# Twelve buffers instead of six for the sample states on the first-half cores

### What does this kernel compute?

```python
h = rmsnorm(x)
qa, ka, va, gdown, ga, qb, kb, vb, gb, mg = split(h @ w_in)
# sample tokens, each with its own state S (dk x 256) for each of 4 + 4 heads
S_new = exp(g) * S + k^T v      # GLA: decay per key dimension; retention: one fixed gamma per head
o = q @ S_new
m = sigmoid(gate_a) * (norm(o_a) * silu(ga)) @ w_gla_up + sigmoid(gate_b) * (norm(o_b) * silu(gb)) @ w_ret_up
x = x + m @ w_out
x = x + (silu(h2 @ w_gate) * (h2 @ w_up)) @ w_down      # h2 = rmsnorm(x)
return rmsnorm(x), new states
```

### What does the change do?

The first-half cores get twelve state buffers. The six new ones lie in a part of SBUF that these cores use only later, for the first gates of the merge (`GATE[2]` and `GATE[3]`) and for its result; the gate copies that write there wait until the stores from the six new buffers have landed. For steps up to 175 a state goes to buffer g modulo 12, for the last unit (176 to 191) to g modulo 6. Six loads are issued ahead of the first step, as before. After each store, up to two loads are issued, each when its buffer was last held by step g-2 or an earlier one; the waits ahead of a load are those of before. In steady state that is one load for each step, ten steps ahead of its use instead of four. The second-half cores have no sample states and run as before.

```diff
-        self.n_sbuf = 6 if ns else 0
+        self.n_sbuf = 12 if ns else 0
...
-        O_S0 += [] if PRE else [room(2048) for i in range(2)]
+        O_S0 += [] if PRE else [room(2048) for i in range(2)] + [O_HTP + 16 * T_OWN + 2048 * i for i in range(6)]
...
-        def uses(j):
-            return len(range(j, g0[8], n_buf))
+        buf_of = [g % 12 if g < g0[7] else g % 6 for g in range(g0[8])]
+
+        def nth_use(g):
+            return buf_of[:g + 1].count(buf_of[g])
+
+        def held_before(g):
+
+            return max([x for x in range(g) if buf_of[x] == buf_of[g]], default=-1)
...
                     w.wait_ge(x3_done, N_X3[("x3", 6, 8)] + 1)
+                    if it[1] >= 2 and NS:
+                        for j in range(6, 12):
+                            w.wait_ge(sn_out[j], 16 * buf_of.count(j))
...
-            for g in range(n_buf):
+            loaded = 6 if NS else 0
+            for g in range(loaded):
                 load_states(g)
             for it in ITEMS:
                 if it[0] == "smp" and it[2] < n_smp(R, it[1]):
                     g = g0[it[1]] + it[2]
                     w.wait_ge(sn_ready, g + 1)
-                    sp.dma_start(out=sample_states(g, gs, rs), in_=S0[g % n_buf]).then_inc(sn_out[g % n_buf], 16)
-                    past = g - 2
-                    if past >= 0 and past + n_buf < g0[8]:
-                        w.wait_ge(sn_out[past % n_buf], 16 * (past // n_buf + 1))
-                        w.wait_ge(snb_ready, past + 1)
-                        load_states(past + n_buf)
+                    sp.dma_start(out=sample_states(g, gs, rs), in_=S0[buf_of[g]]).then_inc(sn_out[buf_of[g]], 16)
+                    for _ in range(2):
+                        if loaded < g0[8] and held_before(loaded) <= g - 2:
+                            past = held_before(loaded)
+                            if past >= 0:
+                                w.wait_ge(sn_out[buf_of[past]], 16 * nth_use(past))
+                                w.wait_ge(snb_ready, past + 1)
+                            load_states(loaded)
+                            loaded += 1
```

More of the change, by code:

```diff
@@ L407, in build_program @@
     cso_in = sem("cso_in"); csp_in = sem("csp_in")
-    s0_in = [sem("s0_in%d" % i) for i in range(6)]
-    sn_out = [sem("sn_out%d" % i) for i in range(6)]
+    s0_in = [sem("s0_in%d" % i) for i in range(12)]
+    sn_out = [sem("sn_out%d" % i) for i in range(12)]
     state_out = sem("state_out"); y_out = sem("y_out")
@@ L949, in step @@
                     w.wait_ge(os_done, g - 1)
-                    act.activation(out=SNB[g % 2], in_=S0[g % n_buf], func=AF.Copy).then_inc(snb_ready, 1)
+                    act.activation(out=SNB[g % 2], in_=S0[buf_of[g]], func=AF.Copy).then_inc(snb_ready, 1)
             w.wait_ge(consts_ready, 1)
@@ L1053, in scalar @@
                             for j in range(n_buf):
-                                w.wait_ge(sn_out[j], 16 * uses(j))
+                                w.wait_ge(sn_out[j], 16 * buf_of.count(j))
                         act.activation(out=MGT[4 * (z % 2) + x][:, 0:n], in_=o, func=AF.Sigmoid).then_inc(emptied[gt.bank[key]], 1)
@@ L1296, in step @@
                     w.wait_ge(outer_done, g + 1)
-                    w.wait_ge(s0_in[g % n_buf], 16 * (g // n_buf + 1))
+                    w.wait_ge(s0_in[buf_of[g]], 16 * nth_use(g))
                     if br:
-                        dve.scalar_tensor_tensor(out=S0[g % n_buf], in0=S0[g % n_buf], scalar=GAMMA[h], in1=ps[7][:, 0:512], op0=ALU.mult, op1=ALU.add).then_inc(sn_ready, 1)
+                        dve.scalar_tensor_tensor(out=S0[buf_of[g]], in0=S0[buf_of[g]], scalar=GAMMA[h], in1=ps[7][:, 0:512], op0=ALU.mult, op1=ALU.add).then_inc(sn_ready, 1)
                     else:
                         for x in range(2):
-                            ins = dve.scalar_tensor_tensor(out=S0[g % n_buf][:, x * 256:(x + 1) * 256], in0=S0[g % n_buf][:, x * 256:(x + 1) * 256],
+                            ins = dve.scalar_tensor_tensor(out=S0[buf_of[g]][:, x * 256:(x + 1) * 256], in0=S0[buf_of[g]][:, x * 256:(x + 1) * 256],
                                                            scalar=EGS[h % 2][:, 2 * j + x:2 * j + x + 1], in1=ps[7][:, x * 256:(x + 1) * 256], op0=ALU.mult, op1=ALU.add)
@@ L1501, in load_states @@
             def load_states(g):
-                sp.dma_start(out=S0[g % n_buf], in_=sample_states(g, sg, sr)).then_inc(s0_in[g % n_buf], 16)
+                sp.dma_start(out=S0[buf_of[g]], in_=sample_states(g, sg, sr)).then_inc(s0_in[buf_of[g]], 16)
             sp.dma_start(out=CST[:, 0:C_CM], in_=cst[:, 0:C_CM]).then_inc(const_in, 16)
```

### Where does the old version spend its time?

One profiled execution on the slowest core, in us unless ns is written; L12 is line 12 of the kernel. 1 busy time (PEld: TensorE's weight loads), 2 busy tenths in 40 slices (PEclk: granted clock), 3 DMA queues, 4 the chain that ended last, 5 costly groups with the idle time before them and its releaser, 6 DMA issues.

```text
span 2241.7 us, 38589 instructions; the slowest of 8 cores (2185.8 to 2241.7 us)
## 1 busy us (share of the span) xinstructions
PE 2039.8 (91%) x14032; PEld 1364.3 (61%) x14032; DVE 796.2 (36%) x1862; ACT 526.4 (23%) x1150; POOL 89.7 (4%) x161
## 2 busy tenths in 40 slices
PE   4887878777888899999999999999999999999996
PEld 3564645555666665666666566666666666666655
DVE  5446464655554544222224611221113111311147
ACT  3142323344554442111112200000000000000045
POOL 2000000000000000000000000000000000000000
PEclk8998989999999999999999999999999999999998
DMA  8385666766666564354564343443334432443254
GB/s 228 78 218 169 190 187 170 207 167 191 176 169 167 149 156 81 78 113 91 99 143 76 57 76 57 78 87 60 75 71 84 76 76 51 91 77 72 51 95 156
DMA packets 87246, 262.91 MB, mean 117 GB/s; under 512 B 9184, under 2 KB 15600, under 8 KB 74096
## 3 DMA queue, kind: packets, MB, share of 16 engines
q0 software_dynamic: 21488, 132.21, 33.0%
q1 hardware_dynamic: 65568, 128.17, 17.3%
HBM read 333.56 MB, written 58.98 MB: 175 GB/s over the span
## 4 chain that ended last, share of the span: by engine, by line
PE 83%; DVE 8%; issue 3%; DMA 3%; ACT 2%; DVEq 0%; ACTq 0%; POOLq 0%; SPq 0%; POOL 0%
PE ps L601 51%; PE ps L813 19%; PE ps L800 5%; PE ps L624 3%; PE ps L736 2%; DMA arena<-sr 1%; DVE arena L1299 1%; DVE arena L1118 1%; DMA arena<-w_rec 1%; PE ps L747 1%; DVE arena L1391 1%; DVE arena L1155 0%; DVE arena L1212 0%; DVE arena L1302 0%; ACT arena L901 0%
## 5 line engine op out<-in xcount | busy, mean ns | idle before, releaser
L601 PE MATMUL ps<-arena 128*128 128x352 bf16 x7728 | 1204.0, 316 | 8.4 <-DMA arena<-w_rec 7.1
L601 PEld LDWEIGHTS ps<-arena 128*128 128x128 bf16 x7728 | 761.3, 99 | 412.7 <-issue 11.0
L813 PE MATMUL ps<-arena 128*128 128x352 bf16 (+3 forms) x2880 | 432.0, 313 | 5.6 <-DVE arena L1412 4.0
L813 PEld LDWEIGHTS ps<-arena 128*128 128x128 bf16 x2880 | 281.2, 98 | 157.4 <-issue 8.9
L1412 DVE TENSOR_TENSOR arena<-arena,ps 128x352 bf16<-128x352 f32 x132 | 68.7, 521 | 545.7 <-PE ps L601 545.7
L1092 ACT ACTIVATE arena<-ps 128x352 f32<-128x352 f32 x132 | 61.2, 464 | 795.9 <-PE ps L601 795.9
L1373 DVE TENSOR_TENSOR arena<-arena,ps 128x352 f32<-128x352 f32 (+3 forms) x240 | 125.0, 521 | 259.9 <-PE ps L813 259.8
L736 PE MATMUL ps<-arena 128*128 128x256 bf16 x384 | 75.3, 279 | 93.7 <-DVE arena L1299 86.0
L624 PE MATMUL ps<-arena 128*128 128x256 bf16 (+1 forms) x1152 | 148.8, 286 | 0.0
L950 ACT ACTIVATE arena<-arena 128x512 bf16<-128x512 f32 x192 | 119.1, 623 | 59.9 <-DVE arena L1299 55.0
L624 PEld LDWEIGHTS ps<-arena 128*128 128x128 bf16 (+1 forms) x1152 | 116.1, 102 | 21.0 <-issue 1.8
(11 more groups left out here) (106 smaller groups left out, 981.3 us busy)
## 6 DMA issues: line engine op xcount, KB each, us to landing
arena<-sr SPq DMA_DIRECT2D x128, 256.0 KB, 3.8
rs<-arena SPq DMA_DIRECT2D x128, 256.0 KB, 3.4
arena<-w_rec POOLq DMA_DIRECT2D x28, 1024.0 KB, 9.5
arena<-w_fd POOLq DMA_DIRECT2D x32, 704.0 KB, 7.2
arena<-w_fg POOLq DMA_DIRECT2D x20, 1024.0 KB, 7.8
arena<-w_fu POOLq DMA_DIRECT2D x20, 1024.0 KB, 10.1
arena<-sg SPq DMA_DIRECT2D x64, 256.0 KB, 3.4
gs<-arena SPq DMA_DIRECT2D x64, 256.0 KB, 3.3
```

The costliest lines, as they stand in the source:

```text
L601: ins = pe.matmul(o, lhsT=wv[:, kt, c0:c0 + m], rhs=h[:, kt, :], start=kt == 0, stop=kt == KT - 1)
L813: ins = pe.matmul(o, lhsT=wv[:, kt, (nt % 2) * 128:(nt % 2) * 128 + 128], rhs=MT[:, kt, t0:t1], start=kt == 0, stop=kt == nk - 1)
```

### How fast was the old version?

| what | us |
|---|---|
| time before, median of 3 runs | 2239.25 (2237.26 to 2241.78) |
| time of the profiled execution | 2243.25 |
| its span, slowest core (6) | 2241.7 |
| spans of the first-half cores 0, 2, 4, 6 | 2232.2, 2231.3, 2239.2, 2241.7 |
| spans of the second-half cores 1, 3, 5, 7 | 2186.7, 2188.3, 2186.5, 2185.8 |
| TensorE busy on core 6 | 2039.8 (91%) |
| VectorE busy on core 6 | 796.2 (36%) |
| ScalarE busy on core 6 | 526.4 (23%) |

### Did it help?

The edit saved 0.59% of the run time.

The changed kernel takes 2227.61 us (median of 6 runs) against 2239.07 us for the kernel before (6 runs): the ratio is 0.9941, with a 95% interval of 0.9921 to 0.9961, which is 9 to 18 us less. One of the six runs, 2377.71 us, was disturbed on one die; such runs, here and in the experiments, are left out of the ratios and of the means over runs, though not of the medians (without this one the median is 2226.64). The time lies 0.9 us from the forecast of 2228.5.

What follows compares the result with a forecast made beforehand. First-half cores, streaming retention states, were taken to set the time. Idle time of 7.6 us and clock of 7.5 us made an upper sum of 15 us, of which 11 was taken: 2228.5 us, within 2220 to 2239.

Steps and rivals of the forecast that it cites:

- Only the late loads are removed: First-half cores' retention steps: twelve buffers end three late-load waits of VectorE, 9.6 us together; traffic, work and round trips stay.
- Some 3.0 of 3.8 us come back: At the 3.80 us wait, ScalarE's head scale allows a start 3.0 us earlier; by that share three waits give 7.6 us.
- The clock behind the waits: TensorE's matmuls behind each late-load wait run at a lowered clock; ending this gives some 2.5 us each, 7.5 for three.
- the upper sum: Idle time and clock gains at the three late-load waits of the first-half cores taken together, 15 us.
- The first reason: At the three waits a shorter gap stays (table load and head scale), behind which the clock may still fall.
- the case that it stood for: The remaining gap stays long enough for the clock to fall; only 3 to 4 us gained; likelier than 2246 us.
- The second reason: Once the first-half cores' late-load waits end, the nearest other chain is soon the longer one; no separate size.
- The GLA steps give nothing: The GLA steps show no such late-load wait and should give nothing.
- The other side: Two loads a step at the start meet a weight transfer, TensorE waits, clock falls: about 2246 us; slower had 0.05.

### Why was the prediction right?

The main cause of the measured outcome: before the change the state loads of the tenth sample step of the first three retention units (steps 9, 41 and 73) landed after VectorE needed them on each first-half core, as they were in flight beside a transfer of 1 MB of weights (11.4 us to landing on core 6 at step 41, with a usual 3.8). Each held VectorE and then TensorE, and behind TensorE's gaps its granted clock fell (0.86 to 0.92 over the eight steps around each place, 1.00 after the change). With loads issued ten steps ahead none is late, and the kernel takes 0.9941 of its former time (interval 0.9921 to 0.9961), 2227.61 us against 2239.07. The runs told of below were made beside other runs of the kernel before, with a median of 2241.91 us.

1. *Only the late loads are removed, 9.6 us of VectorE's waits; round trips stay.* Right. VectorE's wait for retention states, 8.7 to 9.6 us before, is gone on all four first-half cores (cores 0, 2 and 4 had also waited, for 0.7 to 1.1 us, at one or two further steps), while TensorE's waits for the state update went only from 86.0 to 80.0 us. That it is the lead, not the number of buffers, was measured: with twelve buffers and the old lead of four steps VectorE waited 6.5 to 10.6 us again and the kernel took 2238.70 us; with twelve buffers and a lead of six steps it took 2225.61.

2. *Some 3.0 of 3.8 us come back, 7.6 us for three waits, since ScalarE's head scale is the next thing to wait for.* Right in kind, a little high: on core 6 the idle part that came back is 2.1, 2.8 and 1.7 us (how much more the start of the update had moved forward at step 10 than at step 8, 42 than 40, 74 than 72), 6.6 in all. At step 41 VectorE now shows the wait of 0.97 us for that head scale, as expected.

3. *The clock behind the waits gives some 2.5 us each, 7.5 us.* Right. On core 6 it gave 2.7, 2.8 and 1.7 us, 7.1 in all. The group of sixteen matmuls behind step 41 went from 3.62 to 1.91 us, and the stretch after the gap from a granted 0.62 to 1.00. The ratio of 1.9 is close to the 2 between the two levels, 2.4 and 1.2 GHz. By the Trainium skill ("TensorE: Matmul & The Clock Gate", "HAM oscillation") a wait for DMA can drop the clock, so that the next work starts cold; the trace agrees, though here TensorE waited for VectorE, which waited for the DMA. Holding VectorE for 3.47 us at these steps, with every load in time, brought the fall back (granted 0.86 to 0.93 over the eight steps around each place) and took the kernel to 2236.55 us.

4. *Of the upper sum of 15 us, 11 will show, as the shorter gaps may still cost the clock and another chain is soon the longer one.* The number was good, in part by luck. The first reason did not hold, and nor did the case that it stood for, in which the clock falls everywhere and only 3 to 4 us are gained: at all three places TensorE still had a gap, of 1.78 to 1.85 us, and the granted clock stayed at 1.00, both on all four cores. The three places gave 13.7 us on core 6, close to the upper sum, 12.3 on core 4 and 9.8 on core 0, where the late loads had held VectorE for less at the second and third place (2.13 us, then 1.24 and 1.08). The second reason is right in kind: in the profiled executions the span of core 6 fell by 20.1 us and that of core 0 by 7.9, and core 0 took the place of core 6 as the slowest. But over the runs the cores gained 13.6, 13.5, 21.0 and 16.4 us, 16.1 in the mean, which is more than the upper sum; the time, set by the slowest core of each run, fell by 11.5 us by the medians of the six runs each, and by 15.3 us from the 14 other runs of the kernel before (2241.91) to the five of the changed kernel (2226.64).

5. *The GLA steps give nothing.* Right, within 2 us either way: from the last retention step to the end the lead of core 6 went from 20.4 to 20.1 us, of core 4 from 22.5 to 24.4, of core 2 from 11.5 to 10.3 and of core 0 from 9.4 to 7.9.

6. *The other side: a burst of loads makes TensorE wait for weights once more, 2246 us.* It did not happen. Core 6 shows one wait for `w_rec` before and after, 7.1 and 7.9 us.

What was not predicted: why the loads are late. Cutting the three neighbouring weight transfers from 1 MB to 64 KB, with the old six buffers (the output gates are then computed from stale weights), gave 2228.51 us (0.9946 of the kernel before) and left at most 1.0 us of the waits, so it is the weight transfer beside them that slows the loads. What the two compete for was not separated; between 252 and 256 us of core 6 before the change the core's 16 DMA engines were busy for a share of 0.98. By the Trainium skill ("DMA: Bandwidth & Descriptors", "Issuing engines are not separate DMA queues") transfers issued by different engines interleave on the same 16 DMA engines. The trace agrees, with state stores of 256 KB landing in 10.7 us beside the 1 MB and in 3.1 us without it.

Outside the three places, up to step 127, cores 4 and 6 gained another 8.5 and 7.0 us in the profiled executions, and core 0 nothing. This too is the clock: from step 48 to 72 core 6 ran the same 497 matmuls in 73.94 us at a granted 0.91 before and in 69.34 us at 0.96 after, core 4 in 73.86 (0.91) and 69.29 (0.96), core 0 in 70.41 and 70.50, at 0.94 both times. Over all the stretches outside the places, with equal counts of matmuls, TensorE's busy time fell by 7.2 us on core 6 and by 8.6 on core 4, the whole of these gains. Open is what moves these falls, and how much of them the change brings and how much differs from execution to execution. Open too is whether the 0.2% that twelve buffers with the old lead seem to bring (0.9959 to 0.9995) is real.

### What carries over to other kernels?

A prefetch must be deep enough for its slowest landing, at the place where a large transfer of another queue runs beside it; the median landing (3.8 us on core 6) did not show it, the landing at that place (11.4 us) did. A slow landing alone is not yet a loss: the load of step 21 took 10.7 us on core 6 before the change, and nothing waited for it. Once no load was late, more depth brought nothing: six steps did what ten did. Price a wait that reaches TensorE by two terms, the idle time less the wait that lies behind it, and the slower clock after it; here both were about equal, and with several cores at work the sum is to be read on each of them, as another core may be the slowest afterwards.

### What did the runs show of the hardware that was not expected?

The length of the gap ahead does not alone decide whether the clock falls. At step 112 to 114 of core 6 TensorE had a gap of 1.96 us before the change and 1.97 us after it. Timelines of TensorE, before:

```profile
510.10 0.38 PE L736 MATMUL ps<-arena 128*128 128x256 bf16 x2 [1.96 <-DVE arena L1299]
...
510.75 3.26 PE L624 MATMUL ps<-arena 128*128 128x256 bf16 x16
```

and after:

```profile
489.46 0.38 PE L741 MATMUL ps<-arena 128*128 128x256 bf16 x2 [1.97 <-DVE arena L1307]
...
490.11 1.91 PE L629 MATMUL ps<-arena 128*128 128x256 bf16 x16
```

The same instructions behind the same gap took 3.26 us in one and 1.91 in the other. It was no lasting gain: the start of the update was 20.6 us earlier after the change at step 112, 22.2 at step 114 and 20.4 at step 121, so the changed kernel lost as much a few steps later. And first-half cores with the same work differ by up to 9.5 us in one execution (2214.8 to 2224.3 us after), with granted clocks of 0.982 and 0.977; over the five runs after the change core 4 was 8.0 us shorter than core 0 in the mean, over the 14 before it by 0.7.
